# One-layer hybrid decoder step on eight cores: the modulation products, VectorE's last residual and the second norms in another order

## The diff under test

TensorE runs the third product ahead of block 1's transposes, the fourth between `Q(1,0)` and `Q(1,1)`, the fifth behind `Q(1,1)`, and the sixth between the output products `W(0,1)` and `W(0,2)`. The broadcast of sc2's row comes ahead of `W(0,0)`. The first pool projection `Z(k-1,0)` goes behind `Q(k,3)`. VectorE's last residual of a block goes from the end of block k behind the second convolution of block k+1, one of block k+1's first norms behind the second and one behind the third gate input's convolution, and the first two second norms (`n2`) behind the third `btA` (the product of the third gate with its input). ScalarE's squares of block 1 are spread among its other work. GpSimd issues the load of `w_out` ahead of its squared decays, and the load of the sixth weights ahead of the window sums.

```diff
         def ada_bank(pi):
-            return {1: 4, 2: 6, 4: 4}.get(pi, 0)
+            return {1: 4, 2: 6, 3: 6, 5: 4}.get(pi, 0)
...
                 if pi == 2:
                     need(a_th, 4)
                 elif pi == 3:
+                    need(v_ada, 3)
+                elif pi == 4:
                     need(a_T, 8)
-                elif pi == 4:
+                elif pi == 5:
                     need(a_P, 8)
-                elif pi == 5:
-                    need(a_Z, 4)
...
-                need(v_ada, {0: 1, 2: 4, 3: 4}[pi])
+                need(v_ada, {0: 1, 2: 5, 3: 5}[pi])
+                if pi == 3:
+                    need(a_Z, 4)
...
                 Q(k, 2)
                 gates(k, 1)
-                if k == 1:
-                    bcast(3)
+                Q(k, 3)
                 if k >= 1:
                     Z(k - 1, 0)
-                Q(k, 3)
-                if k >= 1:
                     Z(k - 1, 1)
...
                 if k == 0:
+                    ada(2)
                     for i in range(4):
                         T(1, i)
-                    ada(2)
                     Q(1, 0)
+                    ada(3)
                     Q(1, 1)
-                    ada(3)
+                    ada(4)
                     continue
                 if k == 1:
-                    ada(4)
-                    ada(5)
+                    bcast(3)
                 W(k - 1, 0)
                 W(k - 1, 1)
+                if k == 1:
+                    ada(5)
                 W(k - 1, 2)
...
# ScalarE
-                if k == 1:
-                    spread(3, SC2)
-                if k >= 1:
-                    evZ(k - 1, 0)
                 evX(k, 3)
                 evG(k, 3)
                 if k >= 1:
+                    evZ(k - 1, 0)
                     evZ(k - 1, 1)
                 tanh(k, 2)
+                if k == 0:
+                    sq1(1, 0)
...
                 evP(k, 3)
+                if k == 1:
+                    spread(3, SC2)
                 sqW(k - 1, 0)
...
# VectorE
                 if k == 1:
-                    ev_ada(3)
+                    ev_ada(4)
                 conv_of(k, 1)
+                resid(k - 2, 3)
                 if k >= 1:
                     n1(k + 1, 0)
+                conv_of(k, 2)
+                if k >= 1:
                     n1(k + 1, 1)
-                conv_of(k, 2)
-                if k >= 2:
-                    n2(k - 2, 0)
-                    n2(k - 2, 1)
                 conv_of(k, 3)
...
-                for q in range(4):
+                for q in range(3):
                     btA(k, q)
+                if k >= 2:
+                    n2(k - 2, 0)
+                    n2(k - 2, 1)
+                btA(k, 3)
...
+                if k == 0:
+                    ev_ada(2)
...
-                if k == 1:
-                    ev_ada(4)
-                    ev_ada(5)
                 resid(k - 1, 0)
...
-                if k == 0:
-                    ev_ada(2)
+                if k == 1:
+                    ev_ada(5)
                 resid(k - 1, 2)
                 mix(k, 0)
                 mix(k, 1)
                 conv_of(k + 1, 0)
+                if k == 0:
+                    ev_ada(3)
...
                 mix(k, 3)
-                resid(k - 1, 3)
+            resid(NPT - 1, 3)
...
# GpSimd
                 if k == 0:
+                    g.wait_ge(p_ada, 3)
+                    g.dma_start(out=w_out_sb[:].rearrange("p k n -> p (k n)"), in_=w_out).then_inc(d_wout, 16)
                     g.wait_ge(v_n1, 8)
                 for q in range(4):
                     decay2(k, q)
+                if k == 0:
+                    ada(5)
                 pool_adds(k, 3)
-                if k == 0:
-                    g.wait_ge(p_ada, 3)
-                    g.dma_start(out=w_out_sb[:].rearrange("p k n -> p (k n)"), in_=w_out).then_inc(d_wout, 16)
                 hstate(k, 0)
                 hstate(k, 1)
...
                 hstate(k, 3)
-                if k == 0:
-                    ada(5)
```

More of the change, by code:

```diff
@@ L489, in Q @@
                     if k == 2 and q == 1:
-                        need(v_ada, 5)
+                        need(v_ada, 6)
                 else:
@@ L506, in gates @@
                 if k == 1:
-                    need(v_ada, 3)
+                    need(v_ada, 4)
                 for gate in range(2):
@@ L521, in Z @@
                 if k == 0:
-                    need(a_bc, 3)
+                    need(a_bc, 2)
                     need(v_pz, min(g, 2) + 1)
@@ L554, in W @@
                 if k == 0 and i == 1:
-                    need(v_ada, 6)
+                    need(a_bc, 3)
                 for half in range(2):
@@ L964, in act_prog @@
                     sq1(k + 1, 3)
+                if k == 0:
+                    sq1(1, 1)
                 evP(k, 1)
@@ L968, in act_prog @@
                     evP(k, 2)
+                    sq1(1, 2)
                     evP(k, 3)
-                    sq1(1, 0)
-                    sq1(1, 1)
-                    sq1(1, 2)
                     sq1(1, 3)
@@ L982, in act_prog @@
                     mult(0, 1)
+                    evX(1, 0)
                     sq1(2, 0)
@@ L985, in act_prog @@
                     rstd1(2, 0, 2)
-                    evX(1, 0)
                     evG(1, 0)
```

## The program it belongs to

```python
mod = einsum('bd,de->be', silu(c), w_ada) + b_ada            # c: 17 rows on a core
sh1, sc1, ga1, sh2, sc2, ga2 = split(mod, 6)
h = rms(x, g_pre1) * (1 + sc1) + sh1
u = h @ w_in;  xb, gb, pb = split(u, 3)                      # 512 columns each
xc, new_conv = causal_dwconv(xb, conv_buf, w_conv, b_conv)   # 4 taps
hr = rglru(xc, ...)           # two gates r, i = sigmoid(xc @ w), then a scan over time
lru_out = hr * gelu(gb)
pz = multiscale_pool(pb, pool_buf) @ w_pool * pool_scale     # windows 2, 4, 8, 16
x = x + ga1 * rms(concat(lru_out, pz) @ w_out, g_post1)
h2 = rms(x, g_pre2) * (1 + sc2) + sh2
f = conv_gated_ffn(h2 @ w_up)                                # 3 taps, gelu gate, d_ff 2816
x = x + ga2 * rms(f @ w_down, g_post2)
```

## Baseline

| what | before |
|---|---|
| median of 3 runs | 879.28 us (877.32 to 986.6) |
| profiled execution | 877.92 us, span of its slowest core 876.4 us |
| spans of the eight cores | 865.4 to 876.4 us |
| granted TensorE clock, mean of a core | 0.934 to 0.939 |
| busy share: TensorE / VectorE / ScalarE / GpSimd | 85% / 61% / 51% / 30% |
| TensorE busy, 0.0 to 366 us | 244.2 of 745.3 us in all |
| TensorE busy, 366 to 877 us | 501.1 of 511 us |

### One profiled run, no edit

How to read it: one execution, slowest core, us unless ns; L and a number is a source line. 1 busy time by engine, 2 the same in 40 slices (tenths; PEclk the granted TensorE clock), 3 DMA queues, 4 the chain that set the end, 5 groups by cost and what they waited for, 6 DMA issues and landing times.

```text
span 876.4 us, 12972 instructions; the slowest of 8 cores (865.4 to 876.4 us)
## 1 busy us (share of the span) xinstructions
PE 745.3 (85%) x3800; PEld 347.1 (40%) x3800; DVE 532.3 (61%) x809; ACT 450.9 (51%) x860; POOL 262.5 (30%) x315
## 2 busy tenths in 40 slices
PE   0179596895977938399999999999999999999996
PEld 0034232332433424145545445454545444444442
DVE  0035382359797687468988888888888842232232
ACT  3026753556985857356666666666666631211111
POOL 2002261245374634114444443334333420000000
PEclk9979686888998969699999999999999999999999
DMA  8999959341874516852254261212120253223221
GB/s 187 174 169 210 206 98 162 51 145 41 207 217 104 150 55 186 131 141 57 40 109 76 58 120 25 49 25 49 25 40 10 49 180 120 97 96 134 106 96 72
DMA packets 58533, 93.52 MB, mean 107 GB/s; under 512 B 29632, under 2 KB 38220, under 8 KB 57440
## 3 DMA queue, kind: packets, MB, share of 16 engines
q0 software_dynamic: 10848, 35.52, 24.5%
q1 hardware_dynamic: 47064, 55.56, 21.7%
q10 hardware_dynamic: 552, 1.62, 0.6%
HBM read 101.87 MB, written 19.53 MB: 139 GB/s over the span
## 4 chain that ended last, share of the span: by engine, by line
PE 70%; DMA 7%; DVE 7%; issue 7%; ACT 6%; POOL 1%; DVEq 0%; another core or an unknown queue 0%; ACTq 0%; POOLq 0%; SPq 0%
PE ps L597 36%; PE ps L620 17%; DMA sb_stage<-w_ada 4%; PE ps L495 3%; PE ps L434 3%; PE ps L476 2%; DMA modscr<-sb_SC 2%; DVE sb_rt L1217 2%; PE ps L558 2%; PE ps L432 1%; DMA sb_wu<-w_up 1%; PE ps L611 1%; PE ps L538 1%; DVE sb_thi L1195 1%; DVE sb_mixT L1204 1%
## 5 line engine op out<-in xcount | busy, mean ns | idle before, releaser
L597 PE MATMUL ps<-sb_h2raw,sb_wu 128*128 128x512 bf16 (+1 forms) x1760 | 336.3, 353 | 2.0 <-ACT sb_h2raw L745 1.7
L597 PEld LDWEIGHTS ps<-sb_h2raw,sb_wu 128*128 128x128 bf16 x1760 | 166.1, 97 | 171.7 <-issue 6.5
L1509 POOL TENSOR_TENSOR sb_fT<-sb_acc 128x510 bf16<-128x510 f32 (+1 forms) x110 | 122.5, 1113 | 221.8 <-ACT sb_acc L894 168.6
L1262 DVE SCALAR_TENSOR_TENSOR sb_acc<-ps,sb_vecs,sb_acc 128x510 f32<-128x510 f32 (+1 forms) x220 | 142.8, 668 | 56.3 <-ACT sb_acc L890 56.3
L890 ACT ACTIVATE sb_acc<-ps,sb_beff,sb_vecs 128x510 f32<-128x510 f32 x176 | 133.4, 776 | 73.4 <-PE ps L597 72.8
L1266 DVE SCALAR_TENSOR_TENSOR sb_acc<-ps,sb_vecs,sb_acc 128x510 f32<-128x510 f32 (+1 forms) x220 | 136.6, 663 | 0.1
L620 PE MATMUL ps<-sb_wdA,sb_fT 128*128 128x512 bf16 x576 | 126.9, 379 | 0.0
L1278 DVE SCALAR_TENSOR_TENSOR sb_rt<-ps,sb_stats,sb_G 128x1024 f32<-128x1024 f32 x16 | 20.5, 1284 | 110.6 <-ACT sb_stats L700 110.6
L620 PEld LDWEIGHTS ps<-sb_wdA,sb_fT 128*128 128x128 bf16 x576 | 56.4, 98 | 68.0
L901 ACT ACTIVATE sb_rt<-ps 128x1024 f32<-128x1024 f32 x16 | 16.4, 1023 | 121.9 <-PE ps L620 121.9
L495 PE MATMUL ps<-sb_hT,sb_w_in_sb 128*128 128x512 bf16 (+1 forms) x320 | 76.0, 403 | 2.2 <-ACT sb_gg L811 2.2
(11 more groups left out here) (179 smaller groups left out, 796.0 us busy)
## 6 DMA issues: line engine op xcount, KB each, us to landing
sb_stage<-w_ada POOLq DMA_DIRECT2D x6, 2048.0 KB, 58.6
sb_wu<-w_up POOLq DMA_DIRECT2D x22, 512.0 KB, 5.2
sb_x1l<-x1scr SPq DMA_DIRECT2D x17, 512.0 KB, 3.9
yp<-sb_x1l SPq DMA_DIRECT2D x16, 512.0 KB, 2.9
sb_xn<-xp SPq DMA_DIRECT2D x11, 512.0 KB, 9.9
sb_wdA<-w_down POOLq DMA_DIRECT2D x3, 1536.0 KB, 14.3
sb_xr<-xp SPq DMA_DIRECT2D x8, 512.0 KB, 5.9
x1scr<-sb_xr SPq DMA_DIRECT2D x8, 512.0 KB, 3.2
```

What stands on the lines that cost most here:

```text
L597: ins = pe.matmul(ps[:, u_bank(n) + h, 0:N], lhsT=wu[:, j % 4, kk, h, :], rhs=h2T[:, kk, c0:c0 + N], start=(kk == 0), stop=(kk == 7))
L1262: c[h] = ch.inc(v.scalar_tensor_tensor(out=a, in0=u_ps(n, h, 1), scalar=v_ffn(h, j, 1), in1=a, op0=ALU.mult, op1=ALU.add))
L1509: g.tensor_tensor(out=fT[:, j, c0:c0 + N], in0=acc[:, n % 3, 0, 0:N], in1=acc[:, n % 3, 1, 0:N], op=ALU.mult).then_inc(g_f, 1)
```

## Expected

The first 366 us, five time blocks run one after another, were taken to bound the change; the rest moves as a whole. 5 to 8 us from the products plus some 7 from blocks 2 to 4 gave 14: 865 us, range 849 to 877.

## On the chip

New time over old: 0.9918, so faster.

The changed kernel takes 869.23 us (median of 4 runs, 868.28 to 871.3) where the kernel before takes 878.5 us: a ratio of 0.9918, with a 95% interval of 0.9898 to 0.9937. Some 7 to 9 us are gained, against the 14 forecast. Its profiled execution took 868.7 us, with a span of 867.2 us on the slowest core.

A forecast was written before the change was run, and what follows sets the result against it.

The forecast's parts named there:

- The likeliest class: Whole kernel: time within 2% of the kernel before, chance 0.59; faster by over 2% had 0.38, slower 0.03.
- The residual's term: VectorE's last residual holds the second convolution 2.5 us from block 2 on; blocks 2, 3, 4 gain some 7 us.
- The third product hides nothing: Ahead of block 1's transposes: little can hide, weights land near 100 us; transposes come some 9 us later.
- GpSimd's wait: Ahead of block 1's pool sums GpSimd waits for the fourth product; cast for the next gates 19 us late.
- The products' term of 5 to 8 us: Block 1: first output product some 8 us earlier, sixth product gives 3 back; 5 to 8 us left.
- The store of SC2's row: SC2's broadcast waits 16.07 us for it, TensorE's third gate input behind; moving the broadcast removes this, offsetting the late cast.
- The sixth product's cost: Behind two output products of block 1, near 10 us long at the lower clock, it gives 3 us back.
- The feared delay through the late second norms: Moved residual and norms hold the next residuals' loads; with block 1 delayed the full 19 us, about 888 us.

## Review

### Why the prediction was right in its range and wrong in a term

The main cause of the measured gain is one part of the change: VectorE's last residual behind the next block's second convolution. Put alone into the kernel before it gave a ratio of 0.9924 (0.9900 to 0.9947), as much as the whole change with 0.9918 (0.9898 to 0.9937). The moved products, the larger part of the diff (run together with ScalarE's and GpSimd's new orders), gave nothing measurable alone: 0.9985 (0.9968 to 1.0003). Their gain was largely spent on a wait that the change itself made: GpSimd issues the load of the sixth product's weights only after the fourth product, and the change put that issue ahead of the window sums and of the cast for block 1's gates. TensorE waited 11.2 us for that cast (10.8 to 11.2 us on each of the eight cores). With that one issue put back behind the sums, all else as changed, the kernel took 858.67 us, a ratio of 0.9779 (0.9758 to 0.9799).

- **Time and direction.** Forecast were 865 us, between 849 and 877, and a gain of 14 us; measured were 869.23 us and a gain of 7 to 9. The likeliest class, within 2%, is the measured one.
- **The residual's term held, in part by luck.** It was forecast at up to 2.5 us in each of three blocks, some 7 in all. Put alone into the kernel before it brought 6.4 us. In block 2, from VectorE's first `mix` of block 1 to the cast behind the second convolution, 14.0 us became 11.4 on every core. The interval from that cast to block 3's shrank by 2.3 us on the slowest core, from 54.58 to 52.25, and by 1.5 on the average of the eight cores. Of that, 0.86 us is a shorter cast, which the forecast had not counted.
- **The third product hides nothing: held.** Its weights were forecast to land near 100 us. TensorE waited for them until 102.42, 9.8 us long, so the transposes listed behind the product stood still though VectorE had written their input by 101.4, the first of it by 97.8. With the product put back behind the transposes (and the load that waits for it behind the sums) the kernel took 864.2 us, a ratio of 0.984 (0.9807 to 0.9874): the new place of the product and that load costs time.
- **GpSimd's wait: the mechanism held, the size was too small.** Forecast were the fourth product's end near 128, the sums near 129 and the cast near 141 us. Measured were 132.3, 133.8 and 147.3. Three things were missed: ScalarE's last evictions of block 1's transposes stood behind work on the squared decays, which now wait for the third product through GpSimd's load of the output weights, so those evictions began at 118.15 and the first input projection at 120.69; that projection ran at a granted clock of 0.51 from 120 to 126 us, and took 6.0 us where the same work later took 3.6; and the sums took 12.3 us from first to last for 11.1 before. So block 1's first gates came at 148.60, 20 us later than before the change.
- **The products' term of 5 to 8 us is the step that failed, by the price put on GpSimd's wait.** The store of SC2's row, 16 us on the chain, was to make up for a cast 19 us late, so that block 1's input projections would come at most 5 us late. But TensorE had waited only 7.8 us for that store. From block 1's first gates to its first projection of pb it took 29.1 us before the change (128.51 to 157.61) and 17.7 after it (148.60 to 166.30). So 11.4 us were regained of the 20.1 lost, and this projection came 8.7 us late. The first output product, forecast some 8 us earlier, came 4.5 us earlier (176.09 for 180.63).
- **The sixth product's cost was near the forecast, its length was not.** It was put at near 10 us, at the lower clock, and was to give 3 us back. It took 5.6, since TensorE came to it from output products at a granted clock of 1.00. But it lies ahead of the block's last output product, and VectorE's `mix` waits for that one (1.2 us of idle time, released by TensorE, in the kernel as changed). So `mix` came only 2.4 us earlier than before the change, 2.1 less than the first output product. With the products alone it came 1.3 us earlier, and block 3's second cast 0.6. In time 0.4 us were left of the 5 to 8.
- **The other cores tell the same with other sizes.** The rows above are those of each kernel's slowest core. On the average of the eight cores the first projection of pb came 6.2 us late, the first output product 6.1 us early and `mix` 3.7. With the products alone these last two came 3.7 and 1.3 us early, and nothing of it was left at the first product of the FFN.
- **The feared delay through the late second norms did not cost.** In block 4 two new waits for transfers appeared on VectorE, 2.3 and 1.9 us the longest of each. With the norms put back both vanished and the time was 872.57 us, a ratio of 0.9934 (0.9914 to 0.9954), no better than the whole change; other waits took their place.

What stays open: how much the products would bring without GpSimd's wait and without the residual's move was not run. Nor were the new places of the first norms and of ScalarE's squares by themselves. The interval between the casts of blocks 2 and 3 was 51.7 us on the average of the cores in the changed kernel and 53.5 with the residual alone, but the time of the whole shows no gain from it. The difference of the two ratios with and without that wait, 0.9918 less 0.9779, is 12 us of 878.

### What to carry to other kernels

The issue of a load is an instruction in its engine's list: if it waits for a buffer to come free, all that is listed behind it waits, here 14.9 us for a load whose product began 50 us after its issue (132.8 to 182.9 us), and TensorE waited 11.2 us for the cast behind it. Before an item is moved into a wait, read from the trace when its input lands, since a product whose weights land at the wait's end fills nothing and holds what stood behind it. And where a block's path runs through one engine's list, a small reordering at the hand-over between blocks is paid in every block: the one moved residual on VectorE brought as much as the whole change.

### What the runs showed of the hardware

GpSimd's cast of 128x512 took 0.61 us with the residual's product of scales beside it on VectorE, which reads PSUM, and 1.47 us with the first norms beside it, which read both inputs from SBUF. VectorE's rows beside the cast at 210.87 us (the kernel before with the residual alone moved) and at 215.45 us (the kernel before):

```profile
210.59 1.28 DVE L1217 SCALAR_TENSOR_TENSOR sb_rt<-ps,sb_stats,sb_G 128x1024 f32<-128x1024 f32 x1
```

```profile
215.18 2.83 DVE L1122 SCALAR_TENSOR_TENSOR sb_hb<-sb_xn,sb_stats,sb_SC 128x1024 bf16<-128x1024 f32 x2
```

Moving the residual next to the cast took 0.86 us off each one, a gain that the forecast had not counted. The Trainium skill, page "SBUF — State Buffer", section "SBUF: two separate sides", states that a VectorE instruction with two SBUF inputs and a GpSimd instruction that reads SBUF exclude one another, the later one waiting for the earlier to end; both sizes of the cast agree with it. The same shows in the other direction: two products of 128x512 on VectorE took 3.29 us in all with GpSimd's sums beside them, and 1.27 us in the changed kernel with the sixth load's issue put back, where the sums had ended earlier.

TensorE's granted clock made two like products differ by almost two. Windows of the changed kernel around the third and the sixth product (span: length, busy us of TensorE, its weight loads, VectorE, ScalarE and GpSimd, granted clock, share of the DMA engines, GB/s):

```profile
102.40:112.70 10.30, 10.28 (x20) 2.13 (x21) 0.00 (x0) 0.00 (x0) 0.00 (x0) 0.52 0.73 170
...
182.90:188.50 5.60, 5.60 (x21) 1.55 (x22) 4.83 (x5) 5.23 (x9) 5.31 (x5) 1.00 0.00 0
```

The third product followed 9.8 us of idle time and ran at about half the full clock, the 1.2 GHz level; the sixth followed output products and ran at the 2.4 GHz level.
